# A two-layer mixture-of-experts trunk: five homes in turn for the expert weights, down rows in one piece, and two seams reordered

**Profiler page.** How to read it: one execution, slowest core, us unless ns; L and a number is a source line. 1 busy time by engine, 2 the same in 40 slices (tenths; PEclk the granted TensorE clock), 3 DMA queues, 4 the chain that set the end, 5 groups by cost and what they waited for, 6 DMA issues and landing times.

```text
span 1298.5 us, 17218 instructions
## 1 busy us (share of the span) xinstructions
PE 1221.1 (94%) x6518; PEld 576.4 (44%) x6518; DVE 383.4 (30%) x860; ACT 293.9 (23%) x731; POOL 23.6 (2%) x37
## 2 busy tenths in 40 slices
PE   8999999999999999998999999999999999998996
PEld 4566663444443333343344547544444434333332
DVE  2575652221222212121232446321212212222114
ACT  0354331221122111221101233221122112221111
POOL 1100000000000000000000000000000000000000
PEclk9999999999999999999989999999999999999998
DMA  9830579998999999999975228799999999999995
GB/s 331 286 135 5 225 274 417 417 416 361 418 416 417 418 418 419 417 417 413 401 287 202 76 75 323 277 418 417 408 369 417 418 418 417 418 417 417 418 411 217
DMA packets 88205, 449.26 MB, mean 346 GB/s; under 512 B 7473, under 2 KB 7601, under 8 KB 57937
## 3 DMA queue, kind: packets, MB, share of 16 engines
q1 hardware_dynamic: 79776, 416.14, 79.1%
q0 software_dynamic: 8368, 32.28, 7.1%
HBM read 447.34 MB, written 1.05 MB: 345 GB/s over the span
## 4 chain that ended last, share of the span: by engine, by line
PE 63%; DMA 29%; DVE 3%; SPq 2%; issue 2%; ACT 1%; DVEq 0%; POOL 0%; POOLq 0%
DMA ring<-in_l_exp_up_dram 27%; PE bank L1124 25%; PE bank L1137 8%; PE bank L652 8%; PE bank L994 4%; PE bank L1159 3%; PE bank L1081 3%; PE bank L1014 2%; SPq L386 2%; PE bank L696 1%; PE bank L1238 1%; PE bank L722 1%; PE bank L683 1%; PE bank L1104 1%; PE bank L668 1%
## 5 line engine op out<-in xcount | busy, mean ns | idle before, releaser
L1124 PE MATMUL bank<-ring,xg 128*64 128x512 f32 x1952 | 452.6, 594 | 31.6 <-DMA ring<-in_l_exp_up_dram 31.4
L1124 PEld LDWEIGHTS bank<-ring,xg 128*64 128x64 f32 x1952 | 160.0, 137 | 298.0 <-issue 285.2
L1137 PE MATMUL bank<-ring,pt_sb 128*64 128x512 f32 x976 | 233.8, 597 | 13.3 <-ACT pt_sb L1468 12.9
L1926 DVE SCALAR_TENSOR_TENSOR mix<-bank,gate_of,mix 128x256 f32<-128x256 f32 x64 | 31.0, 484 | 434.5 <-ACT mix L1461 434.5
L1940 DVE TENSOR_TENSOR yl<-bank,yh 128x512 fp32r<-128x512 f32 x128 | 88.6, 692 | 165.8 <-ACT yh L1474 165.8
L1137 PEld LDWEIGHTS bank<-ring,pt_sb 128*64 128x64 f32 x976 | 75.2, 136 | 121.3 <-issue 120.9
L1461 ACT ACTIVATE mix<-bank 128x256 f32<-128x256 f32 x64 | 24.6, 385 | 454.7 <-PE bank L1124 454.7
L1474 ACT ACTIVATE yh<-bank 128x512 fp32r<-128x512 f32 x128 | 76.5, 597 | 190.3 <-PE bank L1137 190.3
L652 PE MATMUL bank<-mring,xT 128*128 128x512 f32 (+1 forms) x288 | 117.3, 562 | 1.8 <-DVE ring L1550 1.8
L1934 DVE COPY xg<-bank 128x512 f32<-128x512 f32 x64 | 43.9, 691 | 121.9 <-PE bank L1081 121.9
L1081 PE MATMUL bank<-sel,xh 128*128 128x256 f32 x256 | 76.5, 323 | 2.9 <-DVE xg L1934 1.6
(11 more groups left out here) (237 smaller groups left out, 916.9 us busy)
## 6 DMA issues: line engine op xcount, KB each, us to landing
ring<-in_l_exp_down_dram SPq DMA_DIRECT2D x122, 1024.0 KB, 18.0
ring<-in_l_exp_gate_dram SPq DMA_DIRECT2D x110, 1024.0 KB, 14.8
ring<-in_l_exp_up_dram SPq DMA_DIRECT2D x110, 1024.0 KB, 17.3
ring<-in_l_exp_gate_dram SPq DMA_DIRECT2D x24, 512.0 KB, 13.8
ring<-in_l_exp_up_dram SPq DMA_DIRECT2D x24, 512.0 KB, 15.2
mring<-in_l_w_out_dram POOLq DMA_DIRECT2D x4, 2048.0 KB, 8.7
mring<-in_l_w_qkv_dram POOLq DMA_DIRECT2D x4, 2048.0 KB, 10.0
mring<-in_l_exp_gate_dram SPq DMA_DIRECT2D x6, 1024.0 KB, 13.8
```

The lines of the kernel that those rows point to most:

```text
L1124: ins = mm(bank[1][b * CAP:(b + 1) * CAP, :], xg[buf][k][:, c:c + CAP], wgu(s)[:, :, k, :], start=(k == 0), stop=(k == KD - 1))
L1137: ins = mm(s_bank[n][b * CAP:(b + 1) * CAP, :], comb[:, buf, j * P + b * CAP:j * P + (b + 1) * CAP], wd(s)[:, j, n * 512:(n + 1) * 512], s ...
L1926: stt(h_sb, bank[1][:, FF:2 * FF], gate_of[:, j:j + 1], sil, ALU.mult, ALU.mult).then_inc(S["h_ready"], 1)
```

**Timings so far.**

| | before |
|---|---|
| median of the runs | 1299.69 us |
| the profiled execution's own time | 1300.64 us |
| its span | 1298.5 us |
| TensorE busy | 1221.1 us (94%) |
| DMA moved | 449.26 MB, mean 346 GB/s |
| DMA packets | 88205, of them 57937 under 8 KB |
| the chain that ended last | TensorE 63%, DMA 29% |
| of it the wait for ring<-in_l_exp_up_dram | 27% |

**Task.**

```python
def swiglu(x, gate, up, down):             # one expert; gate, up: 1024 x 256, down: 256 x 1024
    return (silu(x @ gate) * (x @ up)) @ down

for i in range(2):
    x = layer_norm(ALPHA * x + mixer_i(x))     # layer 0: sparse + latent attention; layer 1: 16 heads, causal
    s = sigmoid(x @ router)                    # 64 scores; top 8 inside the best 4 of 8 groups
    y = sum over the 8 picked experts of 2.5 * s_e / sum(s) * swiglu(x, expert_e) + swiglu(x, shared)
    x = layer_norm(ALPHA * x + y)
```

**Modification.** All 64 experts of a layer go round five homes in turn (the last expert excepted, which takes home 0), and a home's next load is always five experts ahead. The pairs are written out on the sync engine and TensorE instead of looped. The down weights are read so that a partition takes rows 2p and 2p+1, which lie next to each other in DRAM (8 KB in one piece), instead of rows p and p+128 (two pieces of 4 KB); the turn of the hidden values takes every second column to match. Between the layers 17 filler products stand instead of 12, three more stand ahead of the first half of the first projection, and ScalarE does the first copies of layer 1 before the second tile's root. At the start the table is asked for when the first half of the first weight chunk has landed, and ahead of the masks.

```diff
-OPENING = 16
-HOME = [1, 2, 3, SIDE, 0, 1, 2, 3, SIDE, 0, 1, 2, 3, 0, SIDE, 2]
-FREED = [(5, 6), (7, 8), (9, 10), (11, 12), (13, 14), (15, 17), (16, 19), (18,)]
+HOME = [(2, 1, 3, SIDE, 0)[e % 5] for e in range(E_N)]
+HOME[E_N - 1] = 0
+TURN = [HOME[:e].count(HOME[e]) + 1 for e in range(E_N)]
+LOADS = [HOME.count(s) for s in range(RING + 1)]
+AHEAD = 5
...
-            sp.wait_ge(chunk_in[0], 16)
+            sp.wait_ge(first_half_in, 16)
+            sp.dma_start(cst[:, P:N_CONST], table[:, P:N_CONST]).then_inc(table_in, 16)
             sp.dma_start(scratch[:, 0:N_MASK], masks).then_inc(masks_in, 16)
             sp.dma_start(pe_sb[:, :], peT).then_inc(masks_in, 16)
-            sp.dma_start(cst[:, P:N_CONST], table[:, P:N_CONST]).then_inc(table_in, 16)
...
                 def load_down(s, d_src):
-                    sp.dma_start(wd(s), d_src.rearrange("(j p) d -> p j d", p=P)).then_inc(S[f"dn_in{s}"], 16)
+                    sp.dma_start(wd(s), d_src.rearrange("(p j) d -> p j d", p=P)).then_inc(S[f"dn_in{s}"], 16)
...
+                def half_gate_up(e, half, second):
+                    ks = slice(4 * half, 4 * half + 4)
+                    for m, src in enumerate((weights("gate", e), weights("up", e))):
+                        sp.dma_start(wgu(HOME[e])[:, m, ks], src.rearrange("(p k) f -> p k f", k=KD)[:, ks]).then_inc(
+                            S[second if half else f"gu_in{HOME[e]}"], 16)
+                def freed_gate_up(w, n):
+                    gate_up_done(w, n + 1)
+                    for e in (2 * n + AHEAD, 2 * n + AHEAD + 1):
+                        if e < E_N - 4:
+                            expert_gate_up(HOME[e], e)
+                        elif e < E_N:
+                            half_gate_up(e, 0, None)
+                            if e % 2:
+                                half_gate_up(e - 1, 1, f"late_in{e // 2 % 2}")
+                                half_gate_up(e, 1, f"late_in{e // 2 % 2}")
+                def freed_down(w, n):
+                    down_done(w, n + 1)
+                    for e in (2 * n + AHEAD, 2 * n + AHEAD + 1):
+                        if e < E_N:
+                            expert_down(HOME[e], e)
+                with sp.Fori(0, windows) as w:
...
+                    freed_down(w, 0)
+                    for n in range(1, PAIRS - 2):
+                        freed_gate_up(w, n)
+                        freed_down(w, n)
-                opening(0)
-                with sp.Fori(0, windows) as w:
-                    with sp.Fori(4, 13) as i:
-                        for q in (2, 3):
-                            pair_down(w, i, q)
-                            pair_gate_up(w, i, q + 1)
...
+                    if l and kh == 0:
+                        keep_clock(3)
                     copied((l, "xT", 0, kh))
...
-                    keep_clock(12)
+                    keep_clock(17)
                     transposed(1, "xT", 0)
...
-                        ins = pe.transpose(bank[1][:, j * P:(j + 1) * P], h_sb[:, j * P:(j + 1) * P], ident)
+                        ins = pe.transpose(bank[1][:, j * P:(j + 1) * P], h_sb[:, j::2], ident)
...
-                    first_octs(w)
-                    with pe.If(w < 1):
-                        shared_down()
-                    with pe.Fori(0, 2) as h:
-                        for odd in range(2):
-                            for j in range(4):
-                                pair(w, h * 2 + (2 + odd), odd, j)
...
+                    for o in range(OCTS):
+                        for j in range(4):
+                            pair(w, o, o % 2, j, first=(o == 0), last=(o == OCTS - 1))
+                        if o == 1:
+                            with pe.If(w < 1):
+                                shared_down()
...
                 for t in range(1 + l):
+                    if t:
+                        n_var += 1
+                        roots(n_var, 1)
                     for kh in range(2):
                         take((l, "xT", t, kh), xT[:, 4 * kh:4 * kh + 4, t * P:(t + 1) * P],
...
-                for t in range(NT):
+                for t in range(1 + l):
                     n_var += 1
                     roots(n_var, 1)
```

More of the change, by code:

```diff
@@ L37 @@
 SIDE = RING
-HOME = [1, 2, 3, SIDE, 0, 1, 2, 3, SIDE, 0, 1, 2, 3, 0, SIDE, 2]
-TURN = [HOME[:e].count(HOME[e]) + 1 for e in range(OPENING)]
-LOADS = [HOME.count(s) + ((E_N - OPENING) // RING if s < RING else 0) for s in range(RING + 1)]
-FREED = [(5, 6), (7, 8), (9, 10), (11, 12), (13, 14), (15, 17), (16, 19), (18,)]
+HOME = [(2, 1, 3, SIDE, 0)[e % 5] for e in range(E_N)]
[3 more added lines that the diff above has]
+AHEAD = 5
 SLOT = 2 * KD * FF + (FF // P) * D
@@ L404, in _ @@
                 load_gate_up(0, A[pre + "sh_gate"], A[pre + "sh_up"])
-                expert_down(0, 4)
-                expert_gate_up(1, 0)
-                expert_down(1, 0)
+                expert_down(HOME[4], 4)
+                expert_gate_up(HOME[1], 1)
+                expert_down(HOME[1], 1)
                 for t in range(NT):
                     sp.wait_ge(o_taken[t], 2 * l + 2)
-                for e in (1, 2):
-                    expert_gate_up(e + 1, e)
-                    expert_down(e + 1, e)
+                for e in (0, 2):
+                    expert_gate_up(HOME[e], e)
+                    expert_down(HOME[e], e)
                 b, v = value((l, "out", 0, 1))
@@ L471, in opening @@
                             gate_up_done(w, 1)
[L472 to L484, removed]
@@ L485, in opening @@
-                    pair_gate_up(w, 4, 2)
-                opening(0)
-                with sp.Fori(0, windows) as w:
-                    with sp.Fori(4, 13) as i:
-                        for q in (2, 3):
-                            pair_down(w, i, q)
-                            pair_gate_up(w, i, q + 1)
[L493 to L501, removed]
+                        for e in (AHEAD, AHEAD + 1):
+                            half_gate_up(e, half, "early_in")
@@ L511, in _ @@
[L511 to L514, removed]
+                        for e in range(AHEAD):
+                            expert_gate_up(HOME[e], e)
+                            expert_down(HOME[e], e)
                 if l == 0:
@@ L1184, in start, with slots_of, pair @@
                     turn_sel(s_bank[0]).then_inc(S["sel0_full"], 1)
-                    gate_up(oct, opening_slots(w, 0), 0, 0, piecewise=True)
-                def opening_slots(w, p):
+                    gate_up(oct, slots_of(w, 0), 0, 0, piecewise=True)
+                def slots_of(w, p):
                     return [(HOME[e], w * LOADS[HOME[e]] + (TURN[e] + (HOME[e] == 0))) for e in (2 * p, 2 * p + 1)]
-                def pair(w, o, buf, j, opens=False, first=False, last=False):
+                def pair(w, o, buf, j, first=False, last=False):
                     at = w * PAIRS + o * 4 + j
@@ L1196, in pair @@
                     half = j % 2
[L1197 to L1201, removed]
+                    slots = slots_of(w, o * 4 + j)
                     if not (first and j == 0):
@@ L1239, in shared_down @@
                                    lnp[:, j, n * 512:(n + 1) * 512], start=False, stop=False, skip_group_check=True)
-                def first_octs(w):
-                    for j in range(4):
-                        pair(w, 0, 0, j, opens=True, first=True)
-                    for j in range(4):
-                        pair(w, 1, 1, j, opens=True)
                 pe.wait_ge(scaled_x, l + 1)
```

**Estimate beforehand.** The prediction took each expert stage as bound by weight bytes, their rate and gaps in their flow. It summed 1299.7 - 13 (rate) - 8 (gap) - 3 (seam) - 1.5 (table) = 1274 and predicted 1275 us, range 1267 to 1287.

**Outcome.** Faster: a run takes 0.83% less time than it did.

The changed kernel takes 1287.47 us (median; 1286.36 to 1290.34) against 1298.63 us of the kernel before (median of four executions now): a ratio of 0.9917, 95% interval [0.9906, 0.9929], 11.2 us or 0.8% faster. The forecast was 1275 us with 1267 to 1287 us: the direction was right and the gain less than half. The span of the profiled execution went from 1298.5 to 1285.5 us.

The account below looks back on a forecast made before the run.

Parts of the forecast that it names:

- The bound of the stage: Expert stages: only bytes, their rate and gaps count; TensorE, 13.8 us a pair against 14.8 for the weights, can follow.
- The gap: Weight flow pausing where the shared expert's down product delays the pairs; five homes should keep it going: 8 us in all.
- The rate: Expert weight stream: with 8 KB down rows at about 424 GB/s, 438 us instead of 445 a layer, 13 us in all.
- The seam: Between the layers: more filler products and an earlier copy keep TensorE's clock for layer 1's first product, 3 us.
- The start: Kernel start: the table, which landed at 22.4 us, is asked for earlier and takes about 1.5 us off.
- What was added on the path: Whole kernel: nothing added lies on the path; the written-out pairs cost instruction reads only.
- The rival: Written-out pairs starve TensorE or the issuing queue; each of 64 loses over 0.4 us, about 1305 us; chance of slower 0.03.

**Why the prediction was right in direction and twice too large.**

The main cause of the measured outcome, 11.2 us faster: half of it is not in the expert stages at all. With the start and the layer seam put back the changed kernel took 1293.29 us, so these two are worth 5.6 us. The two expert stages gave 4.4 and 3.3 us, where 10.5 each were forecast. Of the 13.3 us that are missing there, 7.1 never came: the time from the first gate product to the landing of the last weights shrank by 7.6 and 6.3 us, not by 10.5 each. The 8 KB rows brought 7.1 us of it instead of 13 (the changed kernel against the same with 4 KB rows), the closed pause 6.7 instead of 8. The other 6.2 us came and were not used: the last pairs of a layer run at TensorE's pace, and a part of what the flow of weights gains arrives after the moment that sets the end.

**The bound of the stage: right, until the last pairs.** The forecast read a stage bound by bytes and their rate (DMA share 1.02, 417 GB/s), and concluded that TensorE, with 13.8 us a pair against 14.8 of the weights, can follow. This step failed: it took for granted that the stage ends with its transfers. TensorE can follow at the average; at the end it cannot catch up. In both kernels pairs 29, 30 and 31 (of 0 to 31) start 13.6 to 13.8 us apart. What sets the end is then when TensorE can start pair 29, which in layer 1 of the changed kernel waited 1.09 us for its gate and up weights, plus what TensorE still has to do, and not when the last weights land. Before, the last down weights of layer 0 landed 0.7 us ahead of the product that takes them (639.65 against 640.36 us); now they land 3.9 us ahead (631.03 against 634.93). These 3.2 us are flow that was won and not used.

**Why it got worse there: the order of the queue.** After the gates of pair 29 (experts 58 and 59) the old order still had 14 MB to bring; the new one has 13 MB, because the down weights of expert 58 go ahead of expert 59's gates. From the start of pair 29 to the last landing it was 36.5 us before and is 32.8 us now (layer 0). The order of the requests, the same in both layers:

```
before, behind gate and up 59: down 58, down 59 | 60, 61 (4 MB) | down 60, 61 | 62, 63 (4 MB) | down 62, 63   14 MB
after,  behind gate and up 59: half 60 (1) | down 59, 60 | rest of 60, 61, half 62 (4) | down 61, 62 | rest of 62, 63 (3) | down 63   13 MB
```

With the down loads of experts 58, 60 and 62 alone put behind the gate and up loads that follow them, the same bytes took 1284.72 us (ratio to before 0.9892 [0.9876, 0.9909], against 0.9917 [0.9906, 0.9929] of the change), and each layer ended 1.7 us sooner. In layer 0 up to 0.5 us of that can be a fall of the granted clock, which slowed pair 28 in the changed kernel's execution (8.78 us for its gate product instead of 7.09) and not in this one; layer 1 had no such fall in either. So the order is shown as a cause; it accounts for 1.3 to 1.7 of some 3 us a layer. Pair 28 becomes the next limit: in layer 0 pair 29 then starts 13.6 us behind it, 1.3 us after its own weights had landed. Whether a shift from further ahead brings the rest was not tried.

**The gap: rightly seen, worth a quarter.** The forecast took 8 us for closing the pause after the eighth pair. The pause is closed (420 and 422 GB/s where there had been 62 and 257). With the five homes and the written-out pairs alone the weights arrived 3.5 and 3.2 us sooner in the two layers, close to the 4 us a layer that were counted, but the kernel took 1297.21 us against 1299.32: 2.1 us, and the layers ended 0.9 and 0.8 us sooner. The rest, 2.6 and 2.4 us, did not reach the end; the 1 MB that the new order puts ahead of pair 29 would take 2.5 us at 417 GB/s (an estimate), which fits.

**The rate: the right sign, mis-sized.** This is the other step that failed. The forecast took 424 GB/s for 8 KB rows, with one 2 us window at 426 as its ground, and came to 13 us (its 438 against 445 us a layer make 7, where it wrote 6.5). The rate is 421 over 100 us, and the same 2 us window reads 426 in the changed kernel too. The traces' packets say the same: a 4 KB packet took 163 ns and an 8 KB packet 314 ns, so 12 ns are saved for every two pieces joined; 59 experts have 472 such pairs for each DMA engine, 5.7 us a layer at most; at the flow's own rates, 417.5 and 421 GB/s, 445 us become 441.3. With the 8 KB rows alone the kernel gained 4.3 us; one part of the difference was lost in the pause after the eighth pair, which became longer (39 GB/s from 300 to 305 us instead of 102), as the faster flow ran dry sooner and waited for the same pair. With five homes and old rows the kernel took 1293.46 us, a ratio of 0.9966 against 0.9917, so the rows are worth some 6 us once the pause is closed. The Trainium skill, DMA: Bandwidth & Descriptors, section "Why small descriptors are slow (HBM only)", tells of a fixed overhead of about 3 cycles for each packet. The trace agrees that a packet has a fixed part; its size here, 12 ns for each 8 KB packet that replaces two, is the measured one.

**The seam: right, and a little under.** 3 us were forecast and the two traces show 4.2. The first product of layer 1 takes 6.87 us instead of 10.13; as it took 8.56 to 8.80 us in three other executions with the old seam, the clock's part is 1.7 to 3.3 us from one execution to another. Before, TensorE stood idle for about 1.3 us on either side of its turn at 650 us and the granted clock was 0.52 from 652 to 658 us, the level of 1.2 GHz; now filler products stand in both places and it is 1.00, 2.4 GHz, in the same stretch of the work. The copy that no longer waits for the second tile's root belongs to the gain too; it was not tried alone. The start: 1.5 us forecast, 1.0 in the traces. Both together, by the run with the two put back, 5.6 us.

**What was added on the path: small, not nothing.** The forecast put it at nothing. The turn of the hidden values reads every second column now, and its weight loads took 205 ns on average instead of 140; a pair at TensorE's pace takes 0.07 us longer (13.76 against 13.69 us with the same five homes, pairs 1 to 6 of both layers). Over the last three pairs that is 0.2 us a layer (an estimate).

**The rival, that written-out pairs starve an engine of instructions: not seen.** (Its price does not add up either: 0.4 us in each of 64 pairs on top of 1274 us makes 1300, not 1305.) With homes and unrolled pairs alone the kernel is faster by 0.16% [0.07, 0.26], and the pairs still go at 13.7 us where TensorE sets the pace. Unrolled pairs without the new homes were not tried, so how the 2.1 us divide between the two stays open, a small loss from the unrolling included.

**What to carry to other kernels.**

When a stage is bound by a stream of weights, ask which transfer releases the last stretch that compute runs at its own pace, and what of the stream lies behind it: only bytes, gaps and rate ahead of that transfer are worth their time. Order the queue by when an operand is first needed, above all at the end, and do not thin it at the start to get there (that opened a new pause here). A price that is taken as the difference of two rates needs packets or stretches of one kind; a 2 us window is too short to tell 421 from 426 GB/s: in the kernel before, such windows between 412 and 440 us read 389 to 434 GB/s at a mean of 417 over 100 us.

**What was not expected of the hardware.**

With five homes, when more is queued, the 16 DMA engines drift apart. The time from the first to the last engine's share of one 1 MB transfer averaged 2.9 us in the full flow of the kernel before (1050 to 1150 us; 3.1 at most), and 3.6 us in the changed kernel (4.3 at most; up to 5.8 from 1150 us on). With the five homes and 4 KB rows it was 3.2, with 8 KB rows and the old homes 2.4. A transfer of the changed kernel took 22.8 us from issue to landing instead of 18.5. The Trainium skill, DMA: Bandwidth & Descriptors, section "Why a DMA increments its semaphore by 16 and not by 1", states that the engines of a transfer finish independently and the semaphore counts them, and the spread above agrees with it. The spread does not explain what the order of the last loads cost: with it no smaller (4.1 us) the other order ended sooner. What the spread costs by itself was not tried.

TensorE's clock fell once inside the expert stage of layer 0, while pair 28 ran after an idle wait of 1.95 us. Windows of the changed kernel:

```profile
582.00:584.00 2.00, 1.08 (x6) 0.57 (x8) 0.33 (x1) 0.00 (x0) 0.00 (x0) 1.00 1.00 418
584.00:586.00 2.00, 2.00 (x7) 0.64 (x5) 0.00 (x0) 0.00 (x0) 0.00 (x0) 0.55 1.01 422
586.00:588.00 2.00, 2.00 (x8) 0.73 (x6) 0.00 (x0) 0.00 (x0) 0.00 (x0) 0.60 1.00 418
588.00:590.00 2.00, 2.00 (x12) 0.86 (x10) 0.00 (x0) 0.00 (x0) 0.00 (x0) 1.00 1.01 422
```

The gate product took 8.78 us instead of 7.09. It cost little: the last up weights of pair 29 landed at 597.73 us, and it started at 598.19, straight behind pair 28, so at most 0.5 us. The length of the wait alone does not tell when the clock falls. It fell after 1.95 us here, and after 2.46 and 2.48 us with the 4 KB rows put back; it did not fall after waits of 2.21 us (start and seam put back), 2.00 and 2.01 us (five homes alone) and 1.91 us (layer 1 of the changed kernel) ahead of the same pair 28.
